# Adding x to the output product on VectorE instead of TensorE, in a decoder block with 32 experts

**Trace summary.** One profiled execution on the slowest core, in us unless ns is written; L12 is line 12 of the kernel. 1 busy time (PEld: TensorE's weight loads), 2 busy tenths in 40 slices (PEclk: granted clock), 3 DMA queues, 4 the chain that ended last, 5 costly groups with the idle time before them and its releaser, 6 DMA issues.

```text
span 1190.8 us, 13530 instructions
## 1 busy us (share of the span) xinstructions
PE 1123.2 (94%) x5463; PEld 494.4 (42%) x5463; DVE 258.7 (22%) x537; ACT 177.1 (15%) x386; POOL 24.3 (2%) x47
## 2 busy tenths in 40 slices
PE   7999999989999999999999999999999999999996
PEld 6988778633333333333333333333333333333331
DVE  1435665332111112211111111111111111111112
ACT  2422331021111111111111111111111111111112
POOL 0430000000000000000000000000000000000000
PEclk9999999999999999999999999999999999999999
DMA  9653524757999999999999999999999999999994
GB/s 315 239 168 147 212 71 142 281 230 292 430 430 431 432 432 431 432 432 432 432 432 432 432 432 431 431 432 431 432 432 432 432 431 432 432 431 431 431 428 208
DMA packets 51762, 440.85 MB, mean 370 GB/s; under 512 B 9862, under 2 KB 11192, under 8 KB 27160
## 3 DMA queue, kind: packets, MB, share of 16 engines
q1 hardware_dynamic: 50836, 438.94, 88.3%
q0 software_dynamic: 528, 0.92, 0.3%
q10 hardware_dynamic: 372, 0.62, 0.2%
HBM read 439.02 MB, written 1.05 MB: 370 GB/s over the span
## 4 chain that ended last, share of the span: by engine, by line
PE 60%; DMA 32%; DVE 5%; ACT 1%; issue 1%; DVEq 0%; SPq 0%; ACTq 0%
PE ps L860 35%; DMA ring<-in_w_gate_up 31%; PE ps L537 9%; PE ps L777 2%; PE ps L793 2%; DVE a_sb L1414 2%; PE ps L881 2%; DVE g_sb L1410 1%; DVE g_sb L1406 1%; PE ps L583 1%; PE ps L912 1%; ACT s_sb L1108 1%; PE ps L874 1%; PE ps L709 1%; PE ps L600 1%
## 5 line engine op out<-in xcount | busy, mean ns | idle before, releaser
L860 PE MATMUL ps<-ring,xe 128*64 128x512 f32 x2048 | 453.7, 594 | 34.6 <-DMA ring<-in_w_gate_up 34.6
L860 PEld LDWEIGHTS ps<-ring,xe 128*64 128x64 f32 x2048 | 143.9, 137 | 326.3 <-issue 245.4
L860 PE MATMUL ps<-ring,aT 128*64 128x512 f32 x1024 | 226.8, 595 | 0.0
L1406 DVE TENSOR_SCALAR g_sb<-ps 128x512 f32<-128x512 f32 x32 | 22.1, 692 | 760.7 <-PE ps L860 760.7
L860 PEld LDWEIGHTS ps<-ring,aT 128*64 128x64 f32 x1024 | 70.7, 137 | 133.9 <-issue 133.1
L537 PE MATMUL ps<-bufB,raw 128*128 128x256 f32 x512 | 112.8, 379 | 0.0
L537 PEld LDWEIGHTS ps<-bufB,raw 128*128 128x128 f32 x512 | 96.3, 190 | 12.6
L1108 ACT ACTIVATE s_sb<-g_sb 128x512 f32<-128x512 f32 x32 | 20.1, 629 | 505.7 <-DVE g_sb L1406 505.7
L881 PE MATMUL ps<-y_sb,scat 64*128 64x512 f32 x264 | 74.2, 640 | 0.7 <-ACT y_sb L1118 0.7
L860 PE MATMUL ps<-bufB,onehot 128*64 128x512 f32 x256 | 61.8, 604 | 1.0 <-DVE onehot L1387 1.0
L1118 ACT ACTIVATE y_sb<-ps 128x512 f32<-128x512 f32 x32 | 19.1, 597 | 206.8 <-PE ps L860 206.8
(11 more groups left out here) (225 smaller groups left out, 598.7 us busy)
## 6 DMA issues: line engine op xcount, KB each, us to landing
ring<-in_w_gate_up SPq DMA_DIRECT2D x128, 2048.0 KB, 30.5
ring<-in_w_down SPq DMA_DIRECT2D x64, 2048.0 KB, 35.0
raw<-in_w_in SPq DMA_DIRECT2D x18, 1024.0 KB, 7.2
raw<-in_w_out SPq DMA_DIRECT2D x4, 1024.0 KB, 4.9
raw<-in_w_mem_kv SPq DMA_DIRECT2D x2, 1024.0 KB, 6.5
raw<-in_w_up_nsa SPq DMA_DIRECT2D x4, 512.0 KB, 6.3
raw<-in_w_in SPq DMA_DIRECT2D x2, 560.0 KB, 12.2
x_sb<-in_x SPq DMA_DIRECT2D x2, 512.0 KB, 4.2
```

Of the source, the lines that this page charges most:

```text
L860: m = pe.matmul(ps[SLOTS * h:SLOTS * (h + 1), bank, :], lhs, rhs[:, 512 * h:512 * (h + 1)], start=start, stop=True, skip_group_check=True)
L1406: dve.tensor_scalar(g_sb[:, :], ps[:, GATE_BANK, :], LIMIT, None, ALU.min).then_inc(e_g, 1)
```

**Old kernel.**

| what | value |
|---|---|
| time, median of three runs | 1194.0 us |
| the profiled execution: its time, its span | 1193.1 us, 1190.8 us |
| TensorE matmul busy | 1123.2 us (94%) |
| VectorE busy, ScalarE busy | 258.7 us (22%), 177.1 us (15%) |
| HBM traffic over the span | 370 GB/s mean |
| traffic in a fortieth of the span (29.8 us), from 298 us on | 428 to 432 GB/s, without the last |
| the same, from 268 us to 298 us | 292 GB/s |
| chain of waits that ended last | TensorE 60%, DMA 32%, VectorE 5% |
| matmuls of the experts on arriving weights, idle before them for the ring's DMA | 34.6 us |

**Computes.**

```python
        x = x + merged @ w_out[l]

        x = x + moe_ffn(rms_norm(x, norm_ffn[l]), w_router[l], b_router[l],
                        w_gate_up[l], b_gate_up[l], w_down[l], b_down[l])

    return rms_norm(x, norm_final)

def moe_ffn(h, w_router, b_router, w_gate_up, b_gate_up, w_down, b_down):
    ...
    logits = (hf @ w_router + b_router).astype(jnp.float32)
    top_val, top_idx = lax.top_k(logits, TOP_K)
    weights = jax.nn.softmax(top_val, axis=-1)
    combine = jnp.sum(jax.nn.one_hot(top_idx, N_EXPERTS, dtype=jnp.float32) * weights[..., None], axis=1)
    out = jnp.zeros_like(hf)
    for e in range(N_EXPERTS):
        y = clamped_swiglu(hf @ w_gate_up[e] + b_gate_up[e]) @ w_down[e] + b_down[e]
        out = out + combine[:, e:e + 1].astype(hf.dtype) * y
```

**Modification.** x is no longer multiplied by the identity into banks 0 to 3 ahead of the output product. The product starts those banks itself. VectorE adds x to each finished piece, back into `x_sb`, and multiplies by the gain in a second instruction. ScalarE sums the squares from `x_sb` and not from the bank. The sum is written into the bank afterwards by the same identity matmul on TensorE: for `acc0` ahead of the last transposes, for `acc1` and `acc2` after the last logits, for `acc3` after the counts. In the first projection, `start` of the second bank stands behind the first four blocks of the first bank.

```diff
-            jobs = {"qA": start(pe, "qA"), "qB": start(pe, "qB")}
+            jobs = {name: ps[:, JOBS[name][0], :] for name in ("qA", "qB")}
             for j in range(2):
                 for kh in range(2):
                     w = arrived(pe, "q", kh)
                     for n, (name, o) in enumerate(jobs.items()):
+                        if j == kh == 0:
+                            start(pe, name)
                         for k in range(4 * kh, 4 * kh + 4):
                             if j == n == 0:
                                 pe.wait_ge(s_xk, k + 1)
...
-            def add_x(b):
-
-                o = start(pe, f"acc{b}")
-                pe.matmul(o[:, :], ident, x_sb[:, b // 2, 512 * (b % 2):512 * (b % 2) + 512], start=True, stop=False,
-                          skip_group_check=True)
+            def keep_sum(b):
+
+                pe.wait_ge(s_hx, b + 1)
+                m = pe.matmul(ps[:, JOBS[f"acc{b}"][0], :], ident, x_sb[:, b // 2, 512 * (b % 2):512 * (b % 2) + 512],
+                              start=True, stop=True, skip_group_check=True)
...
-                o = ps[:, JOBS[f"acc{b}"][0], :]
+                o = ps[:, JOBS[f"acc{b}"][0], :] if blocks[0] else start(pe, f"acc{b}")
...
-                                  start=False, stop=(k == KD - 1), skip_group_check=True)
+                                  start=(k == 0), stop=(k == KD - 1), skip_group_check=True)
...
-            for b in range(4):
-                add_x(b)
             product(0, range(KD))
...
             product(3, range(6, KD))
+            keep_sum(0)
             turn_sum(1, 1)
             part_logits(1, 0)
             part_logits(1, 1)
             logits(1)
+            keep_sum(1)
+            keep_sum(2)
 
             pe.wait_ge(s_sel, 2)
...
             m.then_inc(full_of("cnt"), 1)
+            keep_sum(3)
...
-                    act.wait_ge(s_h2, 2 * t + half + 1)
+                    act.wait_ge(s_hx, 2 * t + half + 1)
                     act.wait_ge(s_ss, 4 + 2 * t + half)
-                    o = place(f"acc{2 * t + half}")
-                    act.activation(xjunk[:, :], o, ACT.Square, accum_out=stat[:, 20 + 2 * t + half:21 + 2 * t + half]).then_inc(s_ss, 1)
+                    act.activation(xjunk[:, :], x_sb[:, t, 512 * half:512 * half + 512], ACT.Square, accum_out=stat[:, 20 + 2 * t + half:21 + 2 * t + half]).then_inc(s_ss, 1)
...
-                dve.tensor_tensor(h2[:, t, at], o, gffn[:, at], ALU.mult).then_inc(s_h2, 1)
+                dve.tensor_tensor(x_sb[:, t, at], o, x_sb[:, t, at], ALU.add).then_inc(s_hx, 1)
+                dve.wait_ge(s_hx, 2 * t + half + 1)
+                dve.tensor_tensor(h2[:, t, at], x_sb[:, t, at], gffn[:, at], ALU.mult).then_inc(s_h2, 1)
```

More of the change, by code:

```diff
@@ L352, in build @@
         s_mrg, s_h2, s_val = sem("merged_ready"), sem("sum_copied"), sem("values_used")
+        s_hx = sem("x_added_to_sum")
         s_bparts = sem("bias_parts")
```

**Estimate beforehand.** TensorE's chain of waits was taken to bound the stretch around the change, with DMA full from 300 us. Sum: -3.43 + 0.73 + 0.1 - 1.2 - 0.2 = -4.0 us, giving 1190.0 us, range 1188.0 to 1192.6 us.

**Outcome.** Change in run time: -0.46%.

The changed kernel took 1189.11 us as the median of six runs (1188.62 to 1190.80), against 1193.83 us for the kernel before beside it (six runs). The ratio is 0.9954, with a 95% interval of 0.9945 to 0.9964. The ratio is an estimate from all runs; it stands for 5.5 us, while the two medians lie 4.7 us apart. Repeated later on another occasion, the changed kernel gave 1188.94 us and again 0.9954 (0.9942 to 0.9966).

A forecast was written before the change was run, and what follows sets the result against it.

The forecast's parts named there:

- the term for the clock: Gather before expert 0: refilled matmuls should keep TensorE's clock up, counted as 1.2 us gained.
- the one for the first projection: First projection: starting after one VectorE step gives up to 0.44 us at the front, 0.2 counted at the end.
- the allowance for the refills: Router waits before the counts and gather: identity matmuls of 0.86 us each fit narrowly, 0.1 us allowed.
- The main cause: Ahead of the output product: four identity matmuls leave TensorE's chain, so all of it moves forward by 3.43 us.
- The second VectorE instruction: Last piece of h2: a second VectorE instruction of the same size with its signal costs some 0.73 us.
- the way to the slow side that the prediction named: Router: late refills push counts and gather back at half clock, 6.9 us, near 1198 us; slower by over 0.3%: 0.06.
- the halving: Gather before expert 0: 3.34 us at granted clock 0.50 would take half at full clock, 1.67 us.
- What VectorE's combining keeps: Before expert 0: VectorE's combining would end last after the shorter gather, so 1.2 us of 1.67 is counted.
- That it all reaches the end: Expert 0 onward: DMA stands still just before, is full at 430 GB/s from 300 us, so the whole stream shifts.

**Why the prediction was right.**

The prediction was 1190.0 us with a gain of 4.0, and 1189.1 was measured, 4.7 us under the kernel before by the medians. The traces give 4.0 us of span (1190.8 to 1186.8). The direction and the mechanism held. That the sum meets the traces' 4.0 is in part luck: the term for the clock was 0.30 us too large, the one for the first projection 0.14 and the allowance for the refills 0.10 too cautious, and these nearly cancel. Below, "the stage" is the stretch from the start of the up projections to the start of expert 0, and "refills" are the four identity matmuls that write the sum back into its banks.

**The main cause.** Four identity matmuls that added x ahead of the output product stood on the critical chain of TensorE. With them gone the product starts 27.83 us after the up projections instead of 31.25, which is 3.42 us; predicted were 3.43. The whole stage takes 69.98 us instead of 73.59, 3.61 less. With only the way x is added changed (first projection as before) the stage takes 69.98 us too, and the ratio is 0.9966, some 4 us. With the same four matmuls on the chain again, behind the gather, the stage takes 76.06 us and the whole gain was lost (1195.7 us beside 1194.8 for the kernel before). That loss is not theirs alone: 3.87 us lie where they stand, and 2.21 us ahead of them, where the clock had fallen.

**The second VectorE instruction.** Predicted were 0.73 us on the chain. From the up projections to the gather it takes 68.07 us before and 65.36 after, 2.71 less, so 0.71 us of the 3.42 are given back. The Trainium skill, page "VectorE: DVE Perf Modes", section "The perf-mode tier table (the rule you actually need)", has `tensor_tensor` in float32 in the plain mode from either memory. The trace agrees: 0.70 us each for the addition that reads the bank and for the multiplication that reads only SBUF.

**The refills in the waits.** The prediction held that they fit into TensorE's waits and allowed 0.1 us. In the trace after they cost nothing. When the changed kernel was traced again they cost 1.2 us, since the clock was at 0.50 when they ran. That is the way to the slow side that the prediction named, the refills late and at half clock, in small: two of four matmuls, and in one of the three traces that have refills in the waits.

**The clock at the gather.** Predicted was that refills keep it up, worth 1.2 us: the gather of 3.34 us would take half, 1.67 us less, and VectorE's combining of the expert weights, which then ends last, would keep 0.47 of it. In kind this is shown, with one execution traced of each kernel and two of the changed one. In the four traces with the waits empty (before, first projection alone changed, no refills, refills moved behind the gather) the granted clock was 0.50 in most or all of the gather, which took 3.34 to 3.68 us. In the four with the waits filled it was 1.00 and the gather took 1.94, also in the kernel before with three useless matmuls added. The size was 0.90 us (3.61 in the stage, less 2.71 up to the gather), and 0.91 with the useless matmuls. The term that was mis-sized is the halving: the gather became 1.40 us shorter and not 1.67. Its 3.34 us were not all at half clock, as the clock rose again before its end. The window of the kernel before shows it (length, busy time of five engines, granted clock, DMA share, GB/s):

```profile
268.00:269.00 1.00, 1.00 (x7) 0.25 (x4) 0.98 (x6) 0.14 (x1) 0.00 (x0) 0.82 0.01 4
```

The gathers with 0.50 throughout took 3.68 us. What VectorE's combining keeps was foreseen well: it is 0.50 us. These are ScalarE's rows of before and of after:

```profile
268.86 0.60 ACT L1099 ACTIVATE xg<-ps 128x512 f32<-128x512 f32 x1 [3.64 <-PE ps L860]
269.42 0.37 ACT L972 ACTIVATE cbT<-ps 32x256 f32<-32x256 f32 x1
```

```profile
264.42 0.60 ACT L1103 ACTIVATE xg<-ps 128x512 f32<-128x512 f32 x1 [2.24 <-PE ps L865]
265.47 0.37 ACT L977 ACTIVATE cbT<-ps 32x256 f32<-32x256 f32 x1 [0.46 <-PE ps L934]
```

Before, the copy of the transposed expert weights (cbT) came right behind the copy of the gathered tokens (xg), which waited for the gather. After, it waits for the weights: VectorE's combining, 0.62 us of TensorE, then the copy. In both kernels expert 0 starts 1.22 us after that copy has ended (269.79 to 271.01, 265.84 to 267.06), and in the other six traces 1.21 to 1.22 us. So of the 1.40 us that the gather became shorter, 0.90 arrive. Without the refills the stage is 2.05 us longer than in the changed kernel, as the clock then fell sooner than in the kernel before. Why it did is open. In both traces of the changed kernel with its waits empty TensorE had waited 1.51 us shortly before (0.79 in the kernel before), but in the repeated changed kernel the clock fell as soon with a wait of 0.65 us.

**The first projection.** Predicted were up to 0.44 us at the front, of which 0.2 would reach the end. It came to 0.34 us. From VectorE's first instruction there, the projection starts after 1.03 to 1.04 us in the three traces with the old order and after 0.63 us in the five with the new one. The up projections start 187.47 us after that instruction in the two traces with the old order whose first projection ran at its usual speed, and 187.13 us after it in the three such traces with the new one. The times of whole launches can't show it: alone it gave 0.9994 (0.9985 to 1.0003), and taken out of the changed kernel 0.9966 beside 0.9954, with intervals that overlap.

**That it all reaches the end.** The prediction's reason was that DMA stands still until expert 0 uses chunks and is full afterwards. It did reach the end: expert 0 to the end of the span took 919.7 to 919.9 us in seven of eight traces, with expert 0 anywhere from 267.06 to 274.69 us. The trace shows two parts. The first ten experts take 27.0 us each, and TensorE waits 0.0 us for weights in them, as the ring starts full. From the twelfth on most take 29.1 to 29.2 us each, and waits for the ring's DMA begin. It is the same before and after.

**What the sum left out.** The ratio of 0.9954 is 5.5 us and the medians give 4.7, more than the traces' 4.0. The trace of before is of an execution of 1193.1 us, below the median of its kernel (of 54 timed in all, 25 were under 1194.2 us, the median was 1194.7 and nine were over 1196). Of 12 executions of the changed kernel nine were between 1188.5 and 1189.8 us and three between 1190.8 and 1191.6. The fastest of each differ by 4.35 us. So long executions were also rarer with the change. Traces show two things that lengthen single executions, the clock in the router and a slow first projection; which share each has in the timed ones was not shown.

**What to carry to other kernels.**

Ahead of a loop that is bound by DMA and whose buffers are full, every microsecond of the serial stretch counts at its full size: look for work on its busiest engine that can be done later, in that engine's own waits. Filling TensorE's waits can pay twice, as the work is hidden and the next burst may meet a full clock, but the fit should have room for a half-clock execution. To price a gain of some us in a kernel whose executions differ by as much, compare traces between the same two events, not their ends.

**What the runs showed of the hardware that was not expected.**

**TensorE can run at half speed while the granted clock reads 1.00.** In the first projection of the kernel before with matmuls added in the router's waits, the chain of waits has 25 passes in the first 5.78 us; in the kernel before it has 54 in 6.05. The count of a window takes in every pass that touches it, so it shows less of the difference, 8 against 12 in 1 us. Windows of TensorE alone (length, busy time, granted clock, DMA share, GB/s), first of before, then of the other:

```profile
13.00:14.00 1.00, 1.00 (x12) 1.00 1.05 410
```

```profile
13.00:14.00 1.00, 1.00 (x8) 1.00 1.05 406
```

It lasted about six us there, so the projection took 16.82 us instead of 14.04. It took 15.4 to 15.6 us in the two traces with the refills left out or moved. TensorE had waited 1.1 to 1.5 us ahead of this stage in all traces, in those where it then ran fast too. The Trainium skill, page "TensorE: Matmul & The Clock Gate", section "What's actually happening", says that the low level is the default, that activity releases it, and that one kernel meets the release at another point from run to run. The half-rate passes, in differing number, fit this, but no trace here shows the release itself: the granted clock reads 1.00 throughout the projection. That the engine was slow is read from the passes. Section "Seeing it yourself" of the same page of the Trainium skill warns that clock events in traces can be unreliable.

**The clock fell with no wait of TensorE in the router longer than 1.94 us.** In the kernel before it fell at about 265 us, after that wait; in the one with only the first projection changed it fell at about 262.3 us, as that wait began, in a router of the same work.

**Where the clock falls decides what it costs.** In the trace after it was down for some microseconds in the middle of the experts:

```profile
1060.00:1068.00 8.00, 8.00 (x24) 2.60 (x22) 0.00 (x0) 0.60 (x1) 0.00 (x0) 0.74 1.01 428
```

Between two copies of finished expert outputs by ScalarE 34.0 us passed (1060.66 to 1094.69), where the kernel before took 30.7. The next two took 27.0 us each instead of 27.7 and 29.4, and the end did not move: DMA stayed full and TensorE caught up with the ring. The experts' matmuls sat idle for the ring 32.1 us in this trace instead of 34.6, which fits that. In the kernel before with matmuls added in the waits such a fall came in the last expert, with all weights there:

```profile
1176.00:1179.00 3.00, 3.00 (x12) 0.63 (x12) 0.00 (x0) 0.28 (x1) 0.00 (x0) 0.71 0.01 5
```

There was nothing left to catch up with, and expert 0 to the end took 921.5 us instead of 919.8.
